# Two stores in place of four, and a last half in two pieces, at the end of a hybrid decoder layer

## The diff under test

Both halves of `y` are stored by one transfer of 128 partitions each (256 KB in place of 2 x 128 KB), half 1 on the sync queue and half 0 on ScalarE's queue. The last half is added and squared in two pieces of 256 columns. The matmul that sums over the partition groups becomes three matmuls that accumulate, one for each piece; the step that added two columns of the result goes.

```diff
--- before.py
+++ after.py
@@ -61,6 +61,7 @@
 AHEAD = 4
 OL_EARLY = 14
 PROBS_AFTER = 11
+PIECES = ((0, slice(0, S)), (1, slice(0, S // 2)), (1, slice(S // 2, S)))
 OUT_BANK = {"OL": (4, 0), "OA": (3, 1)}
 GROUP = 4
 SP_COLS = TT * NH + NH
@@ -225,7 +226,7 @@
         rstd_L = own("rstd_L", [P, 1])
         rstd_A = own("rstd_A", [P, 1])
         ms_v = own("ms_v", [P, 1])
-        ms_y = own("ms_y", [P, 2])
+        ms_y = own("ms_y", [P, 3])
         rstd_y = own("rstd_y", [P, 1])
 
         key_no = sb("key_no", [P, P], at_r + 12 * S)
@@ -311,6 +312,11 @@
 
         GATES_B = {("ZA", t - 2): t for t in range(GROUP, 2 * GROUP)}
 
+        def store(queue, half):
+
+            queue.dma_start(args["out"][:, 2 * half * S:2 * (half + 1) * S].rearrange("o (g c) -> g o c", g=2),
+                            y[:, half, :]).then_inc(stored, 16)
+
         block = ctx.enter_context(nc.Block())
 
 
@@ -332,12 +338,9 @@
                     sp.wait_ge(h_picked, 2 * GROUP)
                 sp.dma_start(raw(n)[:, 0:cols_of(kind)], args[kind][i]).then_inc(raw_loaded[SLOT[n]], 16)
 
-            for half, ready in ((0, y_ready_act), (1, y_ready_dve)):
-                sp.wait_ge(ready, 1)
-                for g, rows in enumerate(ROWS):
-                    at = (2 * half + g) * S
-                    sp.dma_start(args["out"][:, at:at + S], y[rows, half, :]).then_inc(stored, 16)
-            sp.wait_ge(stored, 4 * 16)
+            sp.wait_ge(y_ready_dve, 1)
+            store(sp, 1)
+            sp.wait_ge(stored, 2 * 16)
 
 
         @block.tensor
@@ -612,8 +615,11 @@
                     pe.wait_ge(A_squared, 1)
                     nc.tensor.matmul(bank[:, 7, 0:2], pair[:], ms_v[:].broadcast_to([P, 2]), start=True, stop=True
                                      ).then_inc(A_summed, 1)
-            pe.wait_ge(y_squared, 2)
-            nc.tensor.matmul(bank[:, 6, 0:2], pair[:], ms_y[:], start=True, stop=True).then_inc(y_paired, 1)
+            for piece in range(3):
+                pe.wait_ge(y_squared, piece + 1)
+                mm = nc.tensor.matmul(bank[:, 6, 0:2], pair[:], ms_y[:, piece:piece + 1].broadcast_to([P, 2]),
+                                      start=piece == 0, stop=piece == 2)
+            mm.then_inc(y_paired, 1)
 
 
         @block.scalar
@@ -822,15 +828,16 @@
                     act.wait_ge(A_var, 1)
                     activate(rstd_A[:], rstd_A[:], ACT.Sqrt).then_inc(A_std, 1)
                 if kind == "OA" and i == NH + 1:
+                    act.wait_ge(A_squared, 1)
                     square_y(0)
 
-            def square_y(half):
-                act.wait_ge(out_added, half + 1)
-                if half:
-                    act.wait_ge(y_squared, 1)
-                else:
-                    act.wait_ge(A_squared, 1)
-                activate(junk[:], y[:, half, :], ACT.Square, accum_out=ms_y[:, half:half + 1]).then_inc(y_squared, 1)
+            def square_y(piece):
+                act.wait_ge(out_added, piece + 1)
+                half, c = PIECES[piece]
+                if piece:
+                    act.wait_ge(y_squared, piece)
+                activate(junk[:, c], y[:, half, c], ACT.Square, accum_out=ms_y[:, piece:piece + 1]
+                         ).then_inc(y_squared, 1)
 
             for n in range(len(UNITS) + AHEAD):
                 if n < len(UNITS):
@@ -839,11 +846,14 @@
                 if n >= AHEAD:
                     after(*UNITS[n - AHEAD])
             square_y(1)
+            square_y(2)
             act.wait_ge(y_var, 1)
             activate(rstd_y[:], rstd_y[:], ACT.Sqrt).then_inc(y_std, 1)
             act.wait_ge(y_rstd, 1)
             act.wait_ge(y_gained, 1)
             activate(y[:, 0, :], y[:, 0, :], ACT.Copy, scale=rstd_y[:, 0:1]).then_inc(y_ready_act, 1)
+            act.wait_ge(y_ready_act, 1)
+            store(act, 0)
 
 
         @block.gpsimd
@@ -1126,12 +1136,14 @@
                 nc.vector.tensor_tensor(qk_lo[:, k % 2, :], bank[:, 6 + k % 2, :], qk_hi[:, k % 2, :].bitcast(F32),
                                         ALU.subtract).then_inc(qk_split, 1)
 
-            def add_out(half):
-
+            def add_out(piece):
+
+                half, c = PIECES[piece]
                 dve.wait_ge(*used(("OA", NH * half + NH - 1)))
                 dve.wait_ge(recurrent_added, half + 1)
-                nc.vector.scalar_tensor_tensor(out=y[:, half, :], in0=bank[:, OUT_BANK["OA"][half], :], scalar=rstd_A[:, 0:1],
-                                               in1=y[:, half, :], op0=ALU.mult, op1=ALU.add).then_inc(out_added, 1)
+                nc.vector.scalar_tensor_tensor(out=y[:, half, c], in0=bank[:, OUT_BANK["OA"][half], c],
+                                               scalar=rstd_A[:, 0:1], in1=y[:, half, c], op0=ALU.mult, op1=ALU.add
+                                               ).then_inc(out_added, 1)
 
             def add_recurrent(half):
 
@@ -1294,9 +1306,9 @@
 
 
             add_out(1)
+            add_out(2)
             dve.wait_ge(y_paired, 1)
-            step(nc.vector.reduce_sum(rstd_y[:], bank[:, 6, 0:2], AX_X))
-            nc.vector.tensor_scalar(rstd_y[:], rstd_y[:], 1.0 / D, EPS, ALU.mult, ALU.add).then_inc(y_var, 1)
+            nc.vector.tensor_scalar(rstd_y[:], bank[:, 6, 0:1], 1.0 / D, EPS, ALU.mult, ALU.add).then_inc(y_var, 1)
             dve.wait_ge(y_std, 1)
             nc.vector.reciprocal(rstd_y[:], rstd_y[:]).then_inc(y_rstd, 1)
             dve.wait_ge(y_rstd, 1)
```

## What the kernel has to compute

```python
def _rmsnorm(x, g):
    x32 = x.astype(jnp.float32)
    y = x32 * lax.rsqrt(jnp.mean(x32 * x32, axis=-1, keepdims=True) + NORM_EPS)
    return (y * g.astype(jnp.float32)).astype(x.dtype)
...
        attn = _rmsnorm(attn, attn_norm_g[l]) * jax.nn.silu(z_attn)
...
        lru = _rmsnorm(lru, lru_norm_g[l]) * jax.nn.silu(z_lru)
        mixed = jnp.concatenate([attn, lru], axis=-1)
        x = x + jnp.einsum('bsm,md->bsd', mixed, w_out[l])
    return _rmsnorm(x, final_norm_g)
```

## Where the time went without the edit

| what | value |
|---|---|
| time, median of 3 runs | 342.63 us (341.42 to 367.38) |
| the profiled execution | 341.55 us, with a span of 339.8 us on its slowest core (core 1) |
| spans of the 8 cores | 334.6 to 339.8 us |
| TensorE busy (matmuls) | 308.1 us, 91% |
| VectorE, ScalarE, GpSimd busy | 162.1, 123.7, 112.0 us |
| mean granted clock of the cores | 0.979 to 0.990 |
| DMA traffic | 80.10 MB, mean 236 GB/s |

### Its profile

One profiled execution on the slowest core, in us unless ns is written; L12 is line 12 of the kernel. 1 busy time (PEld: TensorE's weight loads), 2 busy tenths in 40 slices (PEclk: granted clock), 3 DMA queues, 4 the chain that ended last, 5 costly groups with the idle time before them and its releaser, 6 DMA issues.

```text
span 339.8 us, 4419 instructions; the slowest of 8 cores (334.6 to 339.8 us)
## 1 busy us (share of the span) xinstructions
PE 308.1 (91%) x1758; PEld 212.7 (63%) x1758; DVE 162.1 (48%) x198; ACT 123.7 (36%) x189; POOL 112.0 (33%) x93
## 2 busy tenths in 40 slices
PE   0499999999999999999999999999972899999990
PEld 0366666663677666657678787777420888888330
DVE  1785786749827125955772133396721432220202
ACT  3324422225244289123443354511312653342101
POOL 6485676700502477950225223491000000000010
PEclk9999999999999999999999999999996799999997
DMA  6999999999256676876965577876999998899942
GB/s 168 318 328 289 281 299 264 269 291 246 68 170 178 185 185 149 222 189 201 279 214 177 183 192 210 224 218 179 283 298 316 341 304 266 241 296 324 330 192 62
DMA packets 23396, 80.10 MB, mean 236 GB/s; under 512 B 2768, under 2 KB 2896, under 8 KB 23248
## 3 DMA queue, kind: packets, MB, share of 16 engines
q1 hardware_dynamic: 22640, 77.60, 76.7%
q10 hardware_dynamic: 736, 2.22, 2.3%
HBM read 79.29 MB, written 0.52 MB: 235 GB/s over the span
## 4 chain that ended last, share of the span: by engine, by line
PE 85%; DMA 8%; DVE 5%; ACT 1%; issue 1%; ACTq 0%
PE bank L346 15%; PE bank L347 13%; PE bank L375 13%; PE bank L348 13%; PE bank L473 8%; DMA raw_ring<-in_xn 6%; PE bank L579 5%; PE bank L568 5%; PE bank L491 3%; PE bank L494 3%; PE bank L493 3%; DMA param<-in_param 2%; PE bank L413 1%; DVE u L1050 1%; PE bank L414 1%; PE bank L382 1%
## 5 line engine op out<-in xcount | busy, mean ns | idle before, releaser
L346 PE MATMUL bank<-xT_hi,w_hl_ring 128*128 128x512 f32 x128 | 52.4, 409 | 13.6 <-DVE w_hl_ring L991 13.4
L991 DVE TENSOR_TENSOR w_hl_ring<-raw_ring,w_hl_ring 128x1024 fp32r<-128x1024 f32 (+1 forms) x26 | 34.6, 1334 | 46.8 <-ACT w_hl_ring L622 46.7
L347 PE MATMUL bank<-xT_lo,w_hl_ring 128*128 128x512 f32 x128 | 51.0, 399 | 0.0
L348 PE MATMUL bank<-xT_hi,w_hl_ring 128*128 128x512 f32 x128 | 50.7, 396 | 0.0
L375 PE MATMUL bank<-raw_ring,own_g 128*64 128x512 f32 x192 | 48.5, 609 | 0.0
L346 PEld LDWEIGHTS bank<-xT_hi,w_hl_ring 128*128 128x128 f32 x128 | 24.7, 193 | 27.6 <-DVE w_hl_ring L991 17.7
L900 POOL TENSOR_TENSOR u_hl<-u,u_hl 128x512 fp32r<-128x512 f32 x8 | 14.3, 1790 | 70.5 <-ACT u_hl L622 70.5
L473 PEld LDWEIGHTS bank<-q_all,raw_ring 128*128 128x128 f32 x256 | 30.1, 191 | 9.3 <-issue 8.9
L962 POOL TENSOR_TENSOR y<-y,gain_out 128x512 f32<-128x512 f32 x1 | 1.3, 1272 | 95.9 <-ACT junk L622 95.9
L622 ACT ACTIVATE w_hl_ring<-raw_ring 128x1024 fp32r<-128x1024 f32 (+1 forms) x26 | 23.1, 888 | 23.8 <-DMA raw_ring<-in_xn 14.0
L473 PE MATMUL bank<-q_all,raw_ring 128*128 128x64 f32 x256 | 31.4, 276 | 0.0
(11 more groups left out here) (171 smaller groups left out, 520.2 us busy)
## 6 DMA issues: line engine op xcount, KB each, us to landing
raw_ring<-in_Q SPq DMA_DIRECT2D x16, 512.0 KB, 6.5
raw_ring<-in_ZL SPq DMA_DIRECT2D x16, 512.0 KB, 7.0
raw_ring<-in_KT SPq DMA_DIRECT2D x16, 512.0 KB, 4.7
raw_ring<-in_ZA SPq DMA_DIRECT2D x16, 512.0 KB, 4.4
raw_ring<-in_V SPq DMA_DIRECT2D x10, 512.0 KB, 7.3
raw_ring<-in_OL SPq DMA_DIRECT2D x9, 512.0 KB, 5.4
raw_ring<-in_x SPq DMA_DIRECT2D x8, 512.0 KB, 7.8
raw_ring<-in_XA SPq DMA_DIRECT2D x8, 512.0 KB, 8.6
```

The lines of the kernel that those rows point to most:

```text
L346: nc.tensor.matmul(dst, a_hi, b_hi, start=start, stop=False)
L347: nc.tensor.matmul(dst, a_hi, b_lo, start=False, stop=False)
L348: return nc.tensor.matmul(dst, a_lo, b_hi, start=False, stop=stop)
L991: ins = nc.vector.tensor_tensor(w_hl[:, r % SPLIT, 1, 0:cols], src[:, 0:cols], w_hl[:, r % SPLIT, 0, 0:cols].bitcast(F32), ALU.subtract)
```

## Forecast, written ahead of the run

Behind the output projection's last matmul, a chain of short steps on four engines and then the stores were taken to set the end. Terms of -0.15 and -0.35 us summed to -0.5 us: 341.6 us, range 340.6 to 342.7.

## Measured

Run time went up by 2.8%.

The change takes 353.05 us (median of 4 runs, 350.26 to 389.35) against 343.25 us before (4 runs, 341.42 to 367.38). The ratio is 1.0277 with a 95% interval of [1.0153, 1.04]: about 9.5 us slower, between 5 and 14.

A forecast was written before the change was run, and what follows sets the result against it.

The forecast's parts named there:

- the term of the stores: At the kernel's end: two queues at once remove holes between store data on busy DMA engines, a gain of 0.35 us.
- The strongest way to slower: Stores and last half: 256 KB transfers prepare longer and collide, halved steps keep fixed cost; 0.5 to 1 us added, 342.9 us.
- The chain of small steps: Between last matmul and stores: pieces about +0.04 us, dropped two-column sum 0.19 us less, net about -0.15 us.
- The serial issue: Stores on the sync queue: four 128 KB issues one after another take 2.41 us, so the last starts 1.8 us late.

## Review

### Why the prediction was wrong

**Main cause.** The kernel became slower because each new store runs on two of the 16 DMA engines. In the one transfer for each half the destination is the output seen as (group, row, column), and the outermost dimension has 2 entries. With it the busy share of the DMA engines settles at 0.13 during the stores, the data flow at no more than 51 GB/s, for 11.4 us, and a core's span ends 13.4 us after the first store's issue, where it was 4.6 us: 8.8 us of about 9.5 us. Cutting each store into two transfers of 64 rows, everything else of the change kept, took the ratio to before from 1.0277 to 0.9982; an output laid out with 128 rows outermost, with the transfers and queues of the change kept, took it to 0.9969. With four entries outermost the busy share was 0.25 and the steady rate 102 GB/s, and the span ended 8.9 to 9.3 us after the first issue. So the number of engines follows the outermost dimension. The count of small packets in a transfer, which I read as one report of the end from each engine, agrees: 2, 4 and 16 for 2, 4 and 64 or 128 entries.

The Trainium skill states this rule in the page "DMA: Bandwidth & Descriptors", section "Why a DMA increments its semaphore by 16 and not by 1": the number of engines is the largest one up to 16 that divides the outermost dimension larger than 1 of both sides. By that rule, a source of 128 partitions and a destination of 2 groups give 2, and the traces agree (130 packets for 128 rows, busy share 0.13). The rule also says that such transfers take the lowest-numbered engines; the traces don't name engines, but the two queues together showed no more than 0.13 in any stretch of 2 us, and one queue alone took as long.

**The step that failed** is the term of the stores. The prediction took their work as 2.2 us of all 16 DMA engines, which were 0.6 to 0.9 busy before, and let two queues at once take away only the holes between, for a gain of 0.35 us. The work was read rightly from the profile before, and it even became smaller (36 to 24 engine-us), but it was divided by 16 because the transfers before had used 16. How a transfer is divided belongs to its shape, and the diff changed the shape: 64 rows outermost became 2 groups outermost. The work ran on two engines for 11.4 us, and the gain of 0.35 us became a loss of 8.8 us.

**The strongest way to slower** was named in the wrong place and too small. It spoke of two transfers that collide on the same 16 engines, for 0.5 to 1 us. Collision of the queues is not what costs: both stores of the change on the one sync queue took as long (ratio 1.0247), and two queues with 64 rows outermost were as fast as before (0.9982).

**The chain of small steps** was right in sign, with half the size. Forecast was a second square that ends at about 1.55 us in place of 1.51 us, and 0.19 us less by the dropped step, net -0.15 us; the chain from the first add to the last scaling went from 2.80 to 2.72 us, -0.08 us. One half add took 0.49 us (0.46 estimated), a half square with its read 0.52 us (0.53). The second square ended 1.64 us after the start of the add, 0.09 us later than forecast: the first add was a little longer, and 0.09 us passed between the two squares. With the pieces and the four stores of before on the sync queue the ratio was 0.9995 [0.9969, 1.0022].

**The serial issue** of four transfers over 2.41 us was rightly named as time that could be taken away in part. With four transfers of 64 rows on two queues the span ended 4.3 to 4.4 us after the first issue in place of 4.6 to 4.7 us: 0.3 us, near the 0.35 us that was forecast. With the two transfers of the change on 16 engines (128 rows outermost, one behind the other in HBM) it ended after 3.2 us. That gain of 1.3 to 1.4 us is more than was forecast, for two reasons. The data flowed for 1.5 us at up to 410 GB/s, above the 0.5 MB in 2.2 us that I had taken as the engines' limit. And the first data came 0.9 us after the issue, where the prediction let the 1.15 us of before stay.

**The range and the chances** were too sure. The chance of slower by over 2% was given as 0.01 because each term of the sum was small; a term that isn't a duration, the number of engines in use, was held fixed without a look. The range also ended at 342.7 us, below the 342.9 us of the prediction's own case for slower.

### What to carry to other kernels

When two transfers are joined into one by a rearranged view, look at which dimension is now outermost on each side: here 2 groups outermost left 14 of 16 DMA engines idle, and the same bytes took 11.4 us in place of 2.7 us. Put the rows outermost, by the layout of the tensor in HBM if need be, or keep separate transfers of 64 rows; at the end of a kernel nothing hides the difference. In the profile, a busy share of the DMA engines that stands still at a low value (0.13, 0.25) while transfers are under way is the sign, and the count of small packets in each transfer (2, 4 or 16 here) agreed with it.

### What the runs showed of the hardware that was not expected

- One DMA engine wrote about 25 GB/s with rows of 2 KB (51 GB/s on two, 102 on four, up to 410 on 16).
- The engine time for the same 0.5 MB differed: 36 engine-us for four transfers of 64 rows on one queue, (17.4% + 16.4%) x 6 us x 16 = 32 for the same four on two queues, 24 for two transfers on two engines, and (11.7% + 11.7%) x 6 us x 16 = 22 for two transfers on 16 engines into 128 rows that lie one behind the other. The change's own rows had the 8 KB stride of before and took 24, so the stride alone is no reason. Whether it is the number of transfers or 16 engines at once on strided rows was not tried.
- The issue of a transfer cost more or less by the shape of its destination. With two groups outermost it took 0.68 us on the sync queue and 1.12 us on ScalarE's queue, with four groups 0.69 and 1.00 us, and with 128 consecutive rows 0.34 and 0.38 us. The four transfers of 64 rows took 2.41 us on the sync queue, 0.6 us each. So two groups outermost are not what makes the issue long; what does was not tried by itself.
